# A two-layer hybrid decoder trunk: the next layer's weight loads and first tiles moved into the gated embedding, and attention's logits issued one double at a time

## The chip, the cores and the metric

The kernel runs on the 8 cores of one Trainium2 chip. Each core computes one of the 8 batch entries with the same program; no data passes between cores. The metric is the device time in microseconds of the slowest core, and lower is better. The engines of a core are named as in the profile: PE is TensorE (its weight loads are PEld), DVE is VectorE, ACT is ScalarE, POOL is GpSimd, SP is SyncE. SP and POOL only start transfers here, apart from a few memsets on POOL.

## The reference

```
for i in range(DEPTH):                                  # DEPTH = 2
    xn = rmsnorm(h, pre_mix_g[i])
    gq, gk, gv, gg, glr, dq, dk, dv = split(xn @ w_in[i])
    log_a = log_sigmoid(glr @ w_gla_a2[i] + b_gla_a[i]) / GLA_TAU
    o_gla = rmsnorm(gla_branch(gq, gk, gv, log_a), gla_norm_g[i]) * silu(gg)
    outs, lses = dilated_branch(dq, dk, dv, rel_bias, dil) for dil in (1, 4, 16)
    o_dil = sum(softmax(lses) * outs)
    h = h + rmsnorm(concat(o_gla, o_dil) @ w_out[i], post_mix_g[i])
    xn = rmsnorm(h, pre_mlp_g[i])
    f = square(relu(xn @ w_mlp_in[i])) @ w_mlp_out[i]
    h = h + rmsnorm(f, post_mlp_g[i])
    h = h + sigmoid(h @ w_ple_gate[i]) * (p[i] @ w_ple_proj[i])
```

A sequence has 2048 positions of width 1024. The mixer has 4 gated-linear-attention heads and 8 heads of causal dilated attention with a band of 128 keys, for dilations 1, 4 and 16, which share one bias table. The last line is the gated per-layer embedding, called the gated embedding below.

## The kernel before, in words

All instructions are written out by hand, engine by engine, in the five functions `pe`, `act`, `dve`, `pool` and `sp`; what stands first on an engine runs first, and waits on semaphores are the only order between engines. Each layer has six stages: `front` (scaled tiles of `h`, turned, times the attention values' weights `wbV`), `gla`, `dilated`, `out_proj`, `mlp` and `ple`. A tile is 128 positions; there are 16.

**The gated embedding, `ple`.** For each tile t PE multiplies the turned tile `hT` by `wgt` (16 matmuls of 512 columns) and then the turned embedding `pT` by `wpp` (4 matmuls), ACT takes the sigmoid into `sgm` (L1157), and DVE multiplies (L1471) and adds to `h` (L1473). At the start of the stage DVE still has the last 8 tiles of the MLP's residual to do (`residual`, L1434 and L1437). A turned tile comes from a transposing DMA on SP's queue (`turned`, L1608) with four buffers. SP's queue also stores each finished tile of `h` to `h_between` (L1676), in order: the transposition of tile t+4, then a wait until DVE has finished tile t, then the store of tile t, and so on. ACT sums squares of finished tiles (`squares_next`, L893) and takes the roots in two parts (`roots_next`, L899 and L901), tiles 0 to 11 at t = 13 and tiles 12 to 15 at the start of the next layer.

**The turn of the layer.** DVE scales tiles 0 and 1 of the next layer into `xsM` at t = 14, tiles 2 and 3 at t = 15 (`scaled_next`, L1211), and the others in the next layer's `front`, each ahead of the cast of one tile of values (L1185). SP transposes tiles 0 and 1 into `xnT` before the store of tile 15 and the rest after it (`turned_next`, L1601). POOL loads `wbV` for the next layer when the residual is done (L1576), and then, in `gla_first`, waits for all of the gated embedding (`v_ple`), sets the ones in `Vst` (L1502), clears `wa2` (L1505) and loads `wglr`, `wa2`, `wbB` and `wbA` (L1506 to L1511). `wpp`, `pT0` and `pT1` lie in the space of `wbA` and `wbB` (`wb_base`), which is why that space is free only at the end of the stage. POOL's loads convert f32 in HBM to bf16 in SBUF.

**Attention, `dilated`.** Work comes in 76 doubles x: a chunk of 512 queries of both heads of a pair against one kind of key block (`DOUBLES`, 19 for each of 4 pairs). PE writes the bias of a double to PSUM (`biases`, L644), adds the logits (`products`, L666), ACT takes the exponential (L1012) into one of four buffers `ebf`, and PE multiplies by the values (`weighted`, L705) for each of the two heads, `(x, 0)` and `(x, 1)`. Kind 4 is dilation 16, kinds 0 and 1 are dilation 1, kinds 3 and 2 dilation 4. The outputs of kinds 0, 1, 3 and 2 of a chunk add up in one PSUM bank for each head: that is a unit. There are three such banks in turn, so the bank of a new target is the one of three targets before (`bank_free`). When a unit ends, DVE adds the dilation-16 part for numerators (L1372) and sums (L1375), ACT takes the inverse of the sums (L1020, L1023), and DVE multiplies the two into `mixT` (`mix`, L1383).

A step b of the loop handles doubles x = 2b and 2b+1:

```
biases(x); biases(x + 1); products(x); products(x + 1)
weighted(x - 2, 0); weighted(x - 1, 0)
if b in PROJ_AT: project(...)
weighted(x - 2, 1); weighted(x - 1, 1)
```

`project` (L620) is 8 matmuls that compute a quarter of the next pair's queries or keys; the table `PROJ_AT` says at which steps its 24 calls stand. Both logit tiles have one PSUM buffer for even x and one for odd x, so `biases(x)` waits for the exponential of x-2. DVE's step has the same shape: it starts with `behind`, which is the `mix` of a unit that ended two steps earlier, then takes the heads 0 of the step, the projection, and the heads 1.

## Time and profile before

| | us |
|---|---|
| median of the 3 runs shown | 1864.84 |
| lowest and highest of them | 1827.81 and 1906.0 |
| profiled execution, its own time | 1823.99 |
| its span on the slowest core (core 0) | 1822.9 |
| spans of the 8 cores | 1811.4 to 1822.9 |
| PE busy in the span | 1719.1 (94%) |
| DVE, ACT, POOL busy | 892.4, 839.1, 107.1 |

The times are of whole executions, so the profiled one has its own time (1823.99) beside the span that its trace covers. Times in the trace count from the start of the span. Layer 0's attention runs from about 200 to 344 us, its gated embedding from 842 to 918, the second layer's `front` to 966, its attention from 1103 to 1247, and its gated embedding from 1746 to the end. The granted clock (PEclk) is 1.00 when PE gets its full 2.4 GHz, and 0.50 at 1.2 GHz.

### The profile page before, as it was taken

To read this page: it belongs to the slowest core of one execution; us is meant where nothing else is said; L and a number is where in the kernel's file an instruction comes from. 1 tells how busy PE (TensorE), PEld (TensorE's weight loads), DVE (VectorE), ACT (ScalarE), POOL (GpSimd) and SP (SyncE) were. 2 spreads that over 40 slices of the span, in tenths; PEclk is the share of its full clock that TensorE was granted. 3 is DMA by queue.
4 is the path that set the end of the run, shared out by engine and by line. 5 is a ranking of instruction groups with operands and counts; after the bars stand their busy time and mean duration, and the time that the engine had idled before them with its cause. 6 is when DMAs were issued, how large, how long until landed. Compare 5 with 4: busy or idle time off the path is not lost.

```text
span 1822.9 us, 32429 instructions; the slowest of 8 cores (1811.4 to 1822.9 us)
## 1 busy us (share of the span) xinstructions
PE 1719.1 (94%) x11635; PEld 854.0 (47%) x11824; DVE 892.4 (49%) x1197; ACT 839.1 (46%) x1416; POOL 107.1 (6%) x118
## 2 busy tenths in 40 slices
PE   5999998899999999999969999989999999999998
PEld 2444566544444444444424455655444444444443
DVE  4557766684510155006565586767844002550075
ACT  7457666764411244016624586767544013440063
POOL 3000000000000000100030000000000000001000
PEclk9999999999999999999989999999999999999999
DMA  9903425855594465666896042267365755557675
GB/s 229 151 1 48 106 54 102 176 136 70 72 133 73 70 81 81 93 100 103 225 163 134 1 81 72 71 112 214 73 80 79 116 78 83 71 74 105 99 147 165
DMA packets 241227, 188.03 MB, mean 103 GB/s; under 512 B 139824, under 2 KB 226096, under 8 KB 240816
## 3 DMA queue, kind: packets, MB, share of 16 engines
q0 software_dynamic: 89776, 94.08, 36.6%
q1 hardware_dynamic: 151296, 91.85, 20.1%
q8 instruction: 100, 1.64, 0.4%
q14 instruction: 55, 0.45, 0.1%
HBM read 235.95 MB, written 23.07 MB: 142 GB/s over the span
## 4 chain that ended last, share of the span: by engine, by line
PE 83%; DVE 4%; issue 4%; DMA 4%; ACT 4%; DVEq 0%; ACTq 0%; SPq 0%; POOL 0%; POOLq 0%
PE pp L383 39%; PE pp L793 22%; PE pp L745 6%; PE pp L620 4%; PE pp L705 3%; PE pp L666 2%; PE pp L644 2%; PE pp L582 1%; DVE tmp L1434 1%; PE pp L565 1%; DMA wbV<-w_in 1%; ACT ebf L1012 1%; DMA xnT<-xsM 1%; DVE h L1437 1%; DMA wbA<-w_mlp_out 1%
## 5 line engine op out<-in xcount | busy, mean ns | idle before, releaser
L1449 DVE SCALAR_TENSOR_TENSOR hidT<-pp,sqr 128x512 bf16<-128x512 f32 x256 | 175.3, 690 | 413.8 <-ACT sqr L1092 413.6
L1092 ACT ACTIVATE sqr<-pp 128x512 f32<-128x512 f32 x256 | 152.8, 597 | 237.4 <-PE pp L383 207.7
L793 PE MATMUL pp<-wbA,hidT 128*128 128x512 bf16 x1002 | 222.5, 379 | 1.7 <-DMA wbA<-w_mlp_out 0.6
L793 PE MATMUL pp<-wbB,hidT 128*128 128x512 bf16 x1004 | 222.6, 379 | 1.3 <-DMA wbB<-w_mlp_out 0.2
L383 PE MATMUL pp<-x2T,wbA 128*128 128x512 bf16 x1006 | 222.7, 379 | 0.9
L383 PE MATMUL pp<-x2T,wbB 128*128 128x512 bf16 x1002 | 222.1, 379 | 1.2
L1112 ACT COPY fbuf<-pp 128x512 f32<-128x512 f32 x64 | 37.2, 581 | 382.3 <-PE pp L793 382.3
L1012 ACT ACTIVATE ebf<-pp 128x1024 bf16<-128x1024 f32 (+1 forms) x152 | 145.6, 1008 | 89.5 <-PE pp L666 88.4
L793 PEld LDWEIGHTS pp<-wbA,hidT 128*128 128x128 bf16 x1024 | 100.2, 98 | 121.5 <-issue 1.0
L793 PEld LDWEIGHTS pp<-wbB,hidT 128*128 128x128 bf16 x1024 | 99.9, 98 | 121.5 <-issue 1.1
L383 PEld LDWEIGHTS pp<-x2T,wbA 128*128 128x128 bf16 x1024 | 100.2, 98 | 120.8
L383 PEld LDWEIGHTS pp<-x2T,wbB 128*128 128x128 bf16 x1024 | 100.2, 98 | 120.8
L1434 DVE SCALAR_TENSOR_TENSOR tmp<-fbuf,rstd,gbc 128x1024 f32<-128x1024 f32 x32 | 41.1, 1284 | 214.9 <-ACT rstd L1129 195.9
L383 PE MATMUL pp<-wgt,hT 128*128 128x512 bf16 x506 | 117.1, 383 | 5.7 <-DMA hT<-xsP 2.9
L705 PE MATMUL pp<-ebf,Vn 128*128 128x128 bf16 x1200 | 94.0, 224 | 23.7 <-DVE sums L1375 14.1
L745 PE MATMUL pp<-wout,mixT 128*128 128x512 bf16 x500 | 109.9, 379 | 0.7
L705 PEld LDWEIGHTS pp<-ebf,Vn 128*128 128x128 bf16 x1200 | 74.0, 100 | 44.1 <-issue 27.2
L383 PEld LDWEIGHTS pp<-wgt,hT 128*128 128x128 bf16 x512 | 50.3, 99 | 67.7 <-issue 9.1
L383 PE MATMUL pp<-wbV,xnT 128*128 128x512 bf16 x249 | 63.8, 409 | 16.7 <-DMA xnT<-xsM 14.0
L745 PEld LDWEIGHTS pp<-wout,mixT 128*128 128x128 bf16 x512 | 50.0, 98 | 60.0
L1157 ACT ACTIVATE sgm<-pp 128x512 f32<-128x512 f32 x64 | 37.7, 597 | 54.1 <-PE pp L383 44.8
L383 PE MATMUL pp<-xnT,wbB 128*128 128x512 bf16 x252 | 60.1, 379 | 1.3 <-ACT glrT L905 1.0
(148 smaller groups left out, 2101.8 us busy)
## 6 DMA issues: line engine op xcount, KB each, us to landing
h<-x SPq DMA_DIRECT2D x32, 512.0 KB, 12.2
wbA<-w_mlp_in POOLq DMA_DIRECT2D x16, 1024.0 KB, 11.4
wbB<-w_mlp_in POOLq DMA_DIRECT2D x16, 1024.0 KB, 11.1
wbA<-w_mlp_out POOLq DMA_DIRECT2D x16, 1024.0 KB, 10.2
wbB<-w_mlp_out POOLq DMA_DIRECT2D x16, 1024.0 KB, 10.3
Vn<-v_natural SPq DMA_DIRECT2D x16, 768.0 KB, 6.0
h_between<-h SPq DMA_DIRECT2D x16, 512.0 KB, 3.1
h<-h_between SPq DMA_DIRECT2D x16, 512.0 KB, 13.3
```

The costliest lines, as they stand in the source:

```text
L383: ins = nc.tensor.matmul(ps, lhsT=lhs_list[i], rhs=rhs_list[i], start=(i == 0), stop=(i == n - 1))
L620: ins = nc.tensor.matmul(bank(7), lhsT=wbs[j % 2][:, dc, pr * 128:(pr + 1) * 128], rhs=xnT[:, dc, tsl], start=(dc == 0), stop=(dc == 7), s ...
L644: nc.tensor.matmul(bank(2 * (g % 2) + hh)[64 * kh:64 * kh + 64, lo:512], lhsT=ident[rows, rows], rhs=biasM[rows, kind, pr, kh, :].unsqueez ...
L705: ins = nc.tensor.matmul(oc, lhsT=vt, rhs=ebf[:, (l * NX + x) % NE, hh * 512 + i * 128:hh * 512 + (i + 1) * 128], start=first, stop=(i == ...
L745: ins = nc.tensor.matmul(PP[t % 4][:, nb_ * 512:(nb_ + 1) * 512], lhsT=mixT[:, kc, t * 128:(t + 1) * 128], rhs=wout[:, kc, nb_ * 512:(nb_ ...
L793: ins = nc.tensor.matmul(bank(OB[tt]), lhsT=hidT[:, blk * 8 + fc, tt * 128:(tt + 1) * 128], rhs=wb[:, fc, :], start=(blk == 0 and fc == 0) ...
L1012: act_(out=ebf[:, g % NE, :].rearrange("p (h q) -> p h q", h=2)[:, :, lo:512], in_=PP[g % 2][:, :].rearrange("p (h q) -> p h q", h=2)[:, : ...
L1092: act_(out=sqr[:, q % 2, :], in_=bank(HB[q % 4]), func=AF.Square).then_inc(a_hsq, 1)
L1112: nc.scalar.copy(out=fbuf[:, tt, ch * 512:(ch + 1) * 512], in_=bank(OB[tt])).then_inc(a_fb, 1)
L1157: act_(out=sgm[:, t % 2, nb_, :], in_=bank((t % 2) * 2 + nb_), func=AF.Sigmoid).then_inc(a_sg, 1)
L1434: v.scalar_tensor_tensor(out=tmp4[:, :], in0=fbuf[:, i % 8, :], scalar=rstd[:, i % 8:i % 8 + 1], in1=gbc[:, 0, :], op0=ALU.mult, op1=ALU.m ...
L1449: v.scalar_tensor_tensor(out=hidT[:, fb * 4 + q // 2, (q % 2) * 512:(q % 2 + 1) * 512], in0=bank(HB[q % 4]), scalar=0.0, in1=sqr[:, q % 2, ...
```

## The change

In the gated embedding of a layer that has a successor: POOL loads `wglr`, `wa2` and `wbB` of the next layer as soon as the down projection is through, and `wbA` when tile 7's projections are done; the ones in `Vst` still wait for the end. To free the space `wpp` gets a place of its own, `pT0` moves to the start of `wbA`, and `pT1` to a place in `fbuf`, so its load now waits for all residual reads (`v_est`). The roots are split 10 and 6 in place of 12 and 4, and the first part is taken at t = 11. DVE scales one tile of the next layer in each of t = 12 to 15, and SP transposes tiles 0, 1 and 2 at t = 13, 14 and 15, each ahead of the store of tile t.

In attention of both layers: `products(x)` comes ahead of `biases(x + 1)`; the projections leave out steps 7, 17, 18, 19 and those from 28, in place of 8, 17, 18 and those from 27; and on DVE `behind` comes after the projection.

```diff
-PROJ_AT = list(range(0, 8)) + list(range(9, 17)) + list(range(19, 27))
+PROJ_AT = list(range(0, 7)) + [8] + list(range(9, 17)) + list(range(20, 28))
...
+    wpp = at("wpp", [128, 2, D], BF16)
     sgm = at("sgm", [128, 2, 2, 512], F32)
-    wpp = nc.alloc_sbuf_tensor_at("wpp", [128, 2, D], BF16, offset=wb_base)
-    pT0 = nc.alloc_sbuf_tensor_at("pT0", [128, 2, 1024], BF16, offset=wb_base + 4096)
-    pT1 = nc.alloc_sbuf_tensor_at("pT1", [128, 2, 1024], BF16, offset=wb_base + 8192)
+    pT0 = nc.alloc_sbuf_tensor_at("pT0", [128, 2, 1024], BF16, offset=wb_base)
+    cur[0] = base + 84 * 1024
+    pT1 = at("pT1", [128, 2, 1024], BF16)
...
-        return t // 2 + 1 if l == 0 else 6 + 2 * l + (1 if t < 12 else 2)
+        return t // 2 + 1 if l == 0 else 6 + 2 * l + (1 if t < 10 else 2)
...
                     biases(x)
+                    products(x)
                     biases(x + 1)
-                    products(x)
                     products(x + 1)
...
-                roots_next(l - 1, 12, 16)
+                roots_next(l - 1, 10, 16)
...
-                if t == 13 and l + 1 < n_layers:
-                    roots_next(l, 0, 12)
+                if t == 11 and l + 1 < n_layers:
+                    roots_next(l, 0, 10)
...
-                behind(x - 6)
-                behind(x - 5)
                 if 0 < x <= NX:
                     taken(x - 2, 0)
                     taken(x - 1, 0)
                 if b in PROJ_AT:
                     project(1 + PROJ_AT.index(b) // 8, PROJ_AT.index(b) % 8)
+                behind(x - 6)
+                behind(x - 5)
...
-                if t >= 14 and l + 1 < n_layers:
-                    scaled_next(l, 2 * t - 28)
-                    scaled_next(l, 2 * t - 27)
+                if t >= 12 and l + 1 < n_layers:
+                    scaled_next(l, t - 12)
...
         def gla_first(l):
-            if l > 0:
-                nc.gpsimd.wait_ge(p_proj, l * 32)
-                nc.gpsimd.wait_ge(v_ple, l * 32)
-                nc.gpsimd.memset(Vst...).then_inc(o_one, 1)
-            else:
+            if l == 0:
                 nc.gpsimd.wait_ge(a_nss, 8)
...
             dma(out=wbB[:, :, :], in_=cols(w_in_d[l], 0, 512)).then_inc(d_wB, 16)
+            if l > 0:
+                nc.gpsimd.wait_ge(p_proj, (l * 16 - 8) * 2)
             dma(out=wbA[:, :, :], in_=cols(w_in_d[l], 512, 512)).then_inc(d_wA, 16)
+            if l > 0:
+                nc.gpsimd.wait_ge(p_proj, l * 32)
+                nc.gpsimd.wait_ge(v_ple, l * 32)
+                nc.gpsimd.memset(Vst...).then_inc(o_one, 1)
...
-            nc.gpsimd.wait_ge(p_m2, (l * 2 + 2) * 16)
+            nc.gpsimd.wait_ge(v_est, (l + 1) * 32)
             nc.gpsimd.wait_ge(d_pT, 16 * (2 * l + 1))
             dma(out=pT1[:, :, :], in_=pv[:, :, 1024:2048]).then_inc(d_pT, 16)
             if l + 1 < n_layers:
 
                 nc.gpsimd.wait_ge(v_h, l * 32 + 32)
                 dma(out=wbV[:, :, :], in_=cols(w_in_d[l + 1], 2576, 512)).then_inc(d_wV, 16)
+                nc.gpsimd.wait_ge(p_m2, (l * 2 + 2) * 16)
                 gla_first(l + 1)
...
-                if l + 1 < n_layers and t == 15:
-                    turned_next(l, 0)
-                    turned_next(l, 1)
+                if l + 1 < n_layers and t >= 13:
+                    turned_next(l, t - 13)
                 nc.sync.wait_ge(v_ple, l * 32 + 2 * t + 2)
...
-                        for u in range(2, 16):
+                        for u in range(3, 16):
                             turned_next(l, u)
```

How it moves instructions, at three places. POOL, from the end of layer 0's down projection into the second layer, before (line numbers are those of the kernel before; `Vst` is the values' tile with its ones, `wa_75` is `wa2`):

```order
56 L1572 DMA pT_100<-p 128x2x1024
57 L1576 DMA wbV<-w_in 128x8x512
58 L1502 MEMSET Vst 128x64x64
59 L1505 MEMSET wa_75 128x1024
60 L1506 DMA wglr<-w_in 128x8x32
61 L1509 DMA wa_75<-w_gla_a 16x256 x4
62 L1510 DMA wbB<-w_in 128x8x512
63 L1511 DMA wbA<-w_in 128x8x512
64 L1523 MEMSET qgz 64x2x2048
```

and the same place after the change (its lines are one to three further down in the file):

```order
56 L1574 DMA pT_100<-p 128x2x1024
57 L1578 DMA wbV<-w_in 128x8x512
58 L1501 MEMSET wa_75 128x1024
59 L1502 DMA wglr<-w_in 128x8x32
60 L1505 DMA wa_75<-w_gla_a 16x256 x4
61 L1506 DMA wbB<-w_in 128x8x512
62 L1509 DMA wbA<-w_in 128x8x512
63 L1513 MEMSET Vst 128x64x64
64 L1525 MEMSET qgz 64x2x2048
```

The memset that waits for the end of the stage stood ahead of the four kinds of loads and now stands behind them.

SP's queue at the end of layer 0's gated embedding (`hT` is the turned tile of the stage, `xnT` that of the next layer, `h_between` the store), before:

```order
64 L1608 DMA_TRANSPOSE hT_94<-xsP1_96 128x8x128
65 L1676 DMA h_between<-h 128x1024 x4
66 L1601 DMA_TRANSPOSE xnT_57<-xsM0_84 128x8x128
67 L1601 DMA_TRANSPOSE xnT_57<-xsM1_85 128x8x128
68 L1676 DMA h_between<-h 128x1024
69 L1601 DMA_TRANSPOSE xnT_57<-xsM2_86 128x8x128
70 L1601 DMA_TRANSPOSE xnT_57<-xsM3_87 128x8x128
```

and after:

```order
64 L1611 DMA_TRANSPOSE hT_94<-xsP1_96 128x8x128
65 L1678 DMA h_between<-h 128x1024 x2
66 L1604 DMA_TRANSPOSE xnT_57<-xsM0_84 128x8x128
67 L1678 DMA h_between<-h 128x1024
68 L1604 DMA_TRANSPOSE xnT_57<-xsM1_85 128x8x128
69 L1678 DMA h_between<-h 128x1024
70 L1604 DMA_TRANSPOSE xnT_57<-xsM2_86 128x8x128
71 L1678 DMA h_between<-h 128x1024
72 L1604 DMA_TRANSPOSE xnT_57<-xsM3_87 128x8x128
```

Three transpositions for the next layer now stand one by one between the last stores, in place of two after the fourth of them.

DVE in layer 0's attention, steps 7 and 8 (`kT` is the cast of a projection, `mixT` the `mix`, `nums` and `sums` the taking of a unit's end), before:

```order
185 L1354 CAST kT<-pp 128x512
186 L1383 TENSOR_TENSOR mixT<-nums,inv 128x512
187 L1372 TENSOR_TENSOR nums<-pp,acc_0_55 64x512
188 L1375 TENSOR_TENSOR sums<-pp,acc_0_55 64x512
189 L1372 TENSOR_TENSOR nums<-pp,acc_0_55 64x512
190 L1375 TENSOR_TENSOR sums<-pp,acc_0_55 64x512
```

and after:

```order
185 L1373 TENSOR_TENSOR nums<-pp,acc_0_55 64x512
186 L1376 TENSOR_TENSOR sums<-pp,acc_0_55 64x512
187 L1355 CAST kT<-pp 128x512
188 L1384 TENSOR_TENSOR mixT<-nums,inv 128x512
189 L1373 TENSOR_TENSOR nums<-pp,acc_0_55 64x512
190 L1376 TENSOR_TENSOR sums<-pp,acc_0_55 64x512
```

The `mix` no longer stands ahead of the head-0 sums, and a projection's cast now lies between the two heads of this unit's end.

## Rows read from the trace of the kernel before

**Rows 1.** The page's first part: busy time and share of the span.

```profile
PE 1719.1 (94%) x11635; PEld 854.0 (47%) x11824; DVE 892.4 (49%) x1197; ACT 839.1 (46%) x1416; POOL 107.1 (6%) x118
```

**Rows 2.** PE's waits: line, waited for, us in total, times, longest.

```profile
PE pp L705 <- DVE sums L1375: 14.1, 9, 2.1
PE pp L383 <- DMA xnT<-xsM: 14.0, 2, 9.1
PE pp L644 <- ACT ebf L1012: 8.0, 15, 0.8
PE pp L705 <- issue: 6.3, 4, 2.3
```

**Rows 3.** PE's timeline at the turn: start, us, instruction [idle before <- releaser].

```profile
873.29 5.30 PE L383 MATMUL pp<-wgt,hT 128*128 128x512 bf16 x16 [2.91 <-DMA hT<-xsP]
...
923.21 13.07 PE L383 MATMUL pp<-wbV,xnT 128*128 128x512 bf16 x47 [4.91 <-DMA xnT<-xsM]
945.37 19.36 PE L383 MATMUL pp<-wbV,xnT 128*128 128x512 bf16 x78 [9.09 <-DMA xnT<-xsM]
```

**Rows 4.** Windows there: length, busy by engine; last PEclk, DMA share, GB/s.

```profile
936.30:945.40 9.10, 0.03 (x1) 0.06 (x2) 2.24 (x3) 0.00 (x0) 2.70 (x1) 0.63 1.20 175
949.40:965.00 15.60, 15.23 (x70) 6.72 (x69) 11.63 (x15) 0.00 (x0) 0.00 (x0) 1.00 0.92 208
```

**Rows 5.** POOL's timeline there.

```profile
842.51 0.70 POOL L1572 DMA_DIRECT2D pT<-p  x1 [12.48 <-PE pp L793]
859.55 0.90 POOL L1576 DMA_DIRECT2D wbV<-w_in  x1 [16.34 <-DVE h L1437]
...
930.99 0.90 POOL L1511 DMA_DIRECT2D wbA<-w_in  x1
```

**Rows 6.** Landing of transpositions: hT 865:880, 890:903; xnT 931:945, 945:960.

```profile
DMA to landing us min/median/max: 7.6/8.4/8.6
...
DMA to landing us min/median/max: 3.0/3.1/3.4
...
DMA to landing us min/median/max: 8.3/13.7/15.2
...
DMA to landing us min/median/max: 3.0/3.1/8.3
```

**Rows 7.** SP's timeline: two issues of transpositions in loaded stretches.

```profile
876.04 4.38 SPq L1608 DMA_TRANSPOSE hT<-xs  x1
...
933.58 7.72 SPq L1601 DMA_TRANSPOSE xnT<-xsM  x1
```

**Rows 8.** DVE's timeline: two tiles of the gated embedding, two of the front.

```profile
905.03 0.69 DVE L1471 TENSOR_TENSOR sgm<-pp,sgm 128x512 f32<-128x512 f32 x1 [1.43 <-PE pp L383]
...
909.35 0.69 DVE L1471 TENSOR_TENSOR sgm<-pp,sgm 128x512 f32<-128x512 f32 x1 [1.43 <-PE pp L383]
...
951.64 1.28 DVE L1211 SCALAR_TENSOR_TENSOR xsM<-h,rstd,gpre 128x1024 bf16<-128x1024 f32 x1
...
953.43 1.28 DVE L1211 SCALAR_TENSOR_TENSOR xsM<-h,rstd,gpre 128x1024 bf16<-128x1024 f32 x1
```

**Rows 9.** PE's timeline in layer 0's attention: steps 8, 19 and 20.

```profile
231.57 0.63 PE L644 MATMUL pp<-biasM,ident_sb 64*64 64x512 bf16 x8
...
235.17 0.38 PE L705 MATMUL pp<-ebf,Vn 128*128 128x128 bf16 x4 [1.73 <-DVE sums L1375]
...
272.31 0.41 PE L644 MATMUL pp<-biasM,ident_sb 64*64 64x512 bf16 x4
...
277.37 0.63 PE L644 MATMUL pp<-biasM,ident_sb 64*64 64x512 bf16 x8
```

**Rows 10.** Window over that attention's steps 27 to 38, columns as in rows 4.

```profile
303.00:342.00 39.00, 28.45 (x616) 21.86 (x615) 24.46 (x34) 27.89 (x32) 3.50 (x4) 0.91 0.80 110
```

**Rows 11.** ACT's timeline there: the exponentials of two steps.

```profile
323.98 1.94 ACT L1012 ACTIVATE ebf<-pp 128x1024 bf16<-128x1024 f32 x2 [0.94 <-PE pp L666]
326.87 1.94 ACT L1012 ACTIVATE ebf<-pp 128x1024 bf16<-128x1024 f32 x2 [0.96 <-PE pp L666]
```

More of the change, by code:

```diff
@@ L1498, in gla_first @@
         def gla_first(l):
-            if l > 0:
-                nc.gpsimd.wait_ge(p_proj, l * 32)
-                nc.gpsimd.wait_ge(v_ple, l * 32)
-                nc.gpsimd.memset(Vst[:, :, :].rearrange("p t (i o e) -> p (t i) o e", o=3, e=64)[:, :, 1, :], 1.0).then_inc(o_one, 1)
-            else:
+            if l == 0:
                 nc.gpsimd.wait_ge(a_nss, 8)
```

1 line of the change is left out of this document (added).

## The prediction

> **What bounds the kernel now.** I read the page first: PE is busy 94% of the span [rows 1], so only PE's idle time and its slow stretches can be won. Next come PE's waits [rows 2]. Four of them belong to this change: 14.1 us on DVE's sums and 8.0 us on the exponential, both in attention; 14.0 us on the transposed `xnT` at the turn of the layer; and 6.3 us under "issue", which the profile gives no releaser for. Then PE's timeline at the turn [rows 3]: the gated embedding ends at about 918.3, PE idles 4.91 us until 923.21, works to 936.3, idles 9.09 us, and ends the front at about 965. The windows [rows 4] show that in the second gap the 16 DMA engines are full (share 1.20), and that PE's clock falls: it is granted 0.63 on average there, between its two levels of 1.2 and 2.4 GHz, and comes back only after matmuls have run again. Last, attention's tail [rows 10]: in 39 us PE is busy 28.45 at a clock of 0.91, ACT 27.89, DVE 24.46. No engine is full, so a chain of waits between them sets the time.
>
> **The turn of the layer.** Before, tile 0 was scaled only after tile 14 was done, so its transposition landed 4.9 us after PE ran out. Now tiles 0 to 2 are scaled at t = 12 to 14 and turned before the last store. The 4.91 us go, less about 0.6 for the last sigmoid, which PE still waits for: start at 918.9. What is late next is tile 3: it is scaled behind tile 15's last adds on DVE, and its transposition stands behind the store of tile 15. DVE was done with tile 15 at about 922.7, with two scalings of 1.28 [rows 8] between; now one lies between before the last adds and one after, so tile 15 is done at 921 and tile 3 is scaled at 922.3, lands 3.5 us later at 925.8, and PE, through with tiles 0 to 2 (1.73 us each) at 924.1, waits 1.7. From there DVE sets the pace: a scaling and a cast come every 1.79 us [rows 8], against 1.73 on PE. Tiles 4 to 15 follow in 12 x 1.79 = 21.5, so tile 15 lands at 947.3, and its matmuls end at 949. Before, the front ended at 965.
>
> This rests on transpositions landing in 3 to 4 us. In the second gap they took 8.3 to 15.2 us; after it 3.1 us as a median [rows 6]. The heavy ones lie beside the loads of `wbB` and `wbA`, issued up to 930.99 [rows 5]. Those loads leave this stretch, so the 9.09 us gap and the slow clock behind it go with them. I take 949.5: a gain of 15.5 us. Bounds: 4.3 if only the first gap goes, 16.5 if all goes well.
>
> **What the loads cost where they go.** From 857.8 POOL issues `pT1` (before at 842.51), from 859.55 `wbV` as before [rows 5], and at about 864 `wbB`; `wbA` follows when tile 7's projection is done, near 885. Each MB took 11 to 17 us, so the engines stay loaded from 858 to about 900, where before only `wbV` was. Beside `wbV` transpositions of `hT` landed in 8.4 us as a median, and without a load in 3.1 [rows 6]; PE waited 2.91 us for one, and its next 16 matmuls took 5.30 at the lower clock [rows 3], where they take 3.62. A tile takes PE 4.32 us (905.03 to 909.35, [rows 8]) and `hT` has four buffers, so from the end of one gate to the need for its successor in the same buffer there are 4 x 4.32 - 3.6 = 13.7 us. A landing of 8.4 to 10.7 fits in that. What may not fit is SP's queue: a transposition's issue took up to 4.38 us there [rows 7], and with the store's 0.5 that is 4.9 per tile against 4.32. Over about six more loaded tiles 0.6 x 6 = 3.6 us pile up, against some 3 us of room. I take 2 us lost; the lower bound is 0, the upper 30 (below).
>
> A rule of the Trainium skill bears on this. "DMA: Bandwidth & Descriptors", section "Queues, rings and completion order", says that each DMA engine takes turns between its queues packet by packet. By that rule a second load queued behind the first on POOL's queue would not slow SP's transpositions further, it would only make the slow stretch longer, and I would take 0 in place of 2. The landings of up to 15.2 us, with two loads queued, against at most 8.6 with one [rows 6], speak against leaning on it.
>
> DVE has 1.43 us free per tile late in the stage [rows 8], and one scaling takes 1.28, so t = 12 to 15 just fit. The roots move from t = 13 to 11 with both table loads and cost ACT the same. The Vst memset does not move in time. `pT1` is needed at t = 8 (about 884) and lands by 870. In the second layer only `pT1` moves, from 1746.70 to about 1762, beside transpositions that had no stall: 0, at most 3 lost.
>
> **Attention, per layer.** (a) Steps 7 and 8. Step 8 ran from 231.57, and step 9 began 3.91 us later, though it had no projection: PE waited 1.73 for the head-0 sums, which stood behind a `mix` [rows 9]. A step with a projection takes about 3.75, one without needs 2.05 of PE. Now step 7 has none, and no unit ends in it, and step 8's projection (1.67) covers the sums. 7.65 for both becomes 5.9: gain 1.7. (b) Step 19 took 272.31 to 277.37, 5.06 [rows 9]; without its projection about 2.6 by PE and ACT: gain 2.5. Its place, step 27, took 3.91 with another wait of 1.73, and with the projection 3.75. (c) The tail, steps 28 to 38. ACT idles 0.94 and 0.96 us ahead of a step's exponentials when no inverse fell in between [rows 11]: PE issued both biases, and the second waited for the exponential of x-1, so the logits of x were late. Now `products(x)` runs under that exponential. ACT had about 8.5 us of such gaps in steps 28 to 38. A step then costs PE 2.05 against two exponentials of 1.82 on ACT and every second step 1.74 for an inverse, 5.4 in two steps where 6.4 was measured. With five such pairs 5 us go. The head-0 sums ahead of `mix` take off 1.5 us more, and about 1.5 stays with the "issue" waits, which I expect to remain: gain 5. Where units end in step 10, `mix` used to fit in a hole ahead of the sums and now stands before the head-1 sums that PE waits for: cost 1. The interleaving itself costs nothing, since two doubles' biases take twice what one's do.
>
> Sum: 1.7 + 2.5 + 5 - 1 = 8.2 per layer, 16.4 in both. By bounds: nothing if each gap returns as another wait; 12 per layer if nearly all of ACT's gaps in the tail go (8.5 of its 39 - 27.89 = 11.1 idle, [rows 10]) and step 10 costs half a us: 1.7 + 2.5 + 8.5 - 0.5.
>
> **The sum.** -15.5 + 2 + 0 - 16.4 = -30. The profiled execution took 1823.99, so on its scale 1794. The lowest of the three runs shown is 3.8 above that and their median 1864.84 is 41 above; the measure of before scatters more than this change is worth. I place the forecast beside the lowest run: **1798 us**. A median that scatters as the one shown could stand at 1835.
>
> **The rivals.**
> - *Slower: SP's queue chokes in the gated embedding.* The mechanism is the issue of a transposition growing to the 7.72 us seen beside two queued loads [rows 7]. Then each tile costs 7.72 + 0.33 on SP against 4.32, 3.7 us for each of about 8 tiles from 862 to 902: +30. With the front's 15.5 won and attention's gain at its low end of 3 per layer: -15.5 + 30 - 6 = +8.5, 1832 on the profile's scale, 1836 beside the lowest run. It decides from an issue above about 4 us on most loaded tiles. For it: the two rows. Against: there the transpositions came back to back, here one per 4.32 us, and 4.38 was the most beside `wbV`.
> - *Attention gives nothing.* The waits on sums and exponentials go and others take their place (head-1 sums behind `mix`, "issue"). For it: DVE was busy 24.46 of 39 us and `mix` waits for ACT in either order. Against: ACT's gaps follow directly from the order of PE. -13.5: 1810, on the runs' scale 1814.
> - *The front keeps its second gap*, because the transpositions themselves fill the engines (share 0.92 with no load beside, [rows 4]). Then -4.3 + 2 - 16.4 = -19: 1805, or 1809. Against: in that very window PE ran without a gap.
> - *The tail becomes ACT's alone.* 12 per layer, all "issue" waits gone too and the clock at 1.00: -15.5 + 2 - 24 = -37.5: 1786, or 1790.
>
> **Chances.** Forecast 0.42, attention nothing 0.19, second gap 0.10, ACT alone 0.22, slower 0.07. Two per cent is about what a measurement of this kernel tells from no change, 36.5 us here. Faster by more than that comes from the ACT case's better half and the forecast's upper edge: 0.27. Slower by over 2% needs the choke at its full price with no gain elsewhere: 0.03. Within 2%: 0.70. The range reaches from 1780 (the ACT case with the timed scale's spread) to 1840 (the choke, and a scattered median).
>
> **What would show it.** In the trace after: `wbV` matmuls of the second layer start within 1 us of the last `pT` matmuls, go on with one wait of 1 to 2 us, and PEclk stays 1.00 there; the front takes 31 us. `hT` transpositions land in 8 to 11 us from 860 to 900, and PE's waits on them sum to 3 to 6 us. "L705 <- DVE sums" falls from 14.1 to under 5, ACT's gaps of 0.95 in the tail to under 0.4, and layer 0's attention from 144 us to 136. It is wrong if `hT` waits exceed 10 us, if the front is over 36 us, or if the tail keeps its length with new waits.

## The result

| | median us | lowest to highest | ratio of the kernel to the one before, 95% interval |
|---|---|---|---|
| before, run beside it | 1828.28 | 1824.21 to 1906.0 | |
| after | 1818.38 | 1817.3 to 2015.26 | 0.9953 [0.9941, 0.9966] |

The change makes the kernel 0.5% faster, some 8.6 us, within the 2% that the forecast called no change. The forecast was 1798, 20 us lower, and the gain is under a third of the 30 us that its terms add up to. Comparisons leave disturbed runs out; the high ends in the tables are such runs.

The profiled execution took 1817.38 us, its span 1816.3 on core 5. To see where the time went I cut each core's span at marks that any kernel here has: the first exponential of an attention, the first `wout` matmul, the first `wgt` and the last `wpp` matmul of a gated embedding, and the first `wglr` matmul behind the front. Means over the 8 cores, worked out from the traces:

| stage | before | after | difference | forecast |
|---|---|---|---|---|
| attention of layer 0 | 141.4 | 136.8 | -4.6 | -8.2 |
| gated embedding of layer 0 | 74.6 | 88.6 | +14.0 | +2 |
| turn of the layer and front | 48.9 | 33.2 | -15.7 | -15.5 |
| attention of the second layer | 142.6 | 139.4 | -3.2 | -8.2 |
| gated embedding of the second layer | 71.5 | 71.6 | 0 | 0 |

The other stages agree within 0.2 us. So the front gave what was forecast, the loads took nearly all of it back a stage earlier, and attention gave half of what was forecast.

The page of the kernel after, first part (compare [rows 1]):

```profile
PE 1729.4 (95%) x11824; PEld 857.3 (47%) x11824; DVE 894.3 (49%) x1197; ACT 841.6 (46%) x1416; POOL 107.2 (6%) x118
```

PE's busy times can't be set side by side, as the page of before holds 189 matmuls fewer (x11635). PE's waits, columns as in [rows 2]:

```profile
PE pp L384 <- DMA hT<-xsP: 11.8, 2, 8.6
PE pp L706 <- DVE sums L1376: 10.3, 6, 2.1
PE pp L645 <- ACT ebf L1013: 8.7, 17, 1.7
PE pp L706 <- issue: 5.6, 5, 2.6
...
PE pp L384 <- DMA hT<-xs: 2.1, 1, 2.1
...
PE pp L384 <- DMA xnT<-xsM: 1.4, 2, 1.0
```

The 14.0 us on `xnT` are 1.4 now. In their place stand 13.9 us on `hT`, the operand of the gated embedding. The sums cost 10.3 after 14.1, the exponentials 8.7 after 8.0. PE's timeline from the gated embedding through the turn (compare [rows 3]):

```profile
874.60 6.50 PE L384 MATMUL pp<-wgt,hT 128*128 128x512 bf16 x16 [8.57 <-DMA hT<-xsP]
...
888.41 3.61 PE L384 MATMUL pp<-wgt,hT 128*128 128x512 bf16 x16 [2.13 <-DMA hT<-xs]
...
900.42 5.30 PE L384 MATMUL pp<-wgt,hT 128*128 128x512 bf16 x16 [3.22 <-DMA hT<-xsP]
...
928.41 3.61 PE L384 MATMUL pp<-wbV,xnT 128*128 128x512 bf16 x16 [0.24 <-issue]
932.42 1.89 PE L384 MATMUL pp<-wbV,xnT 128*128 128x512 bf16 x8 [0.40 <-DMA xnT<-xsM]
936.53 5.34 PE L384 MATMUL pp<-wbV,xnT 128*128 128x512 bf16 x24 [2.22 <-DVE Vst L1186]
942.91 17.43 PE L384 MATMUL pp<-wbV,xnT 128*128 128x512 bf16 x80 [1.04 <-DMA xnT<-xsM]
```

Both gaps of [rows 3] at the turn are gone (4.91 and 9.09 are now 0.24 and 1.04). Three waits for `hT` have come, 13.92 us, where before there was one of 2.91. Sixteen matmuls take 6.50 and 5.30 us behind two of them, against 3.61: 4.6 us of low clock, 1.7 before. Together (13.92 - 2.91) + (4.6 - 1.7) = 13.9, against a difference of 14.2 between this core's stage, 90.8 us, and that of core 0 before, 76.6.

POOL's timeline of the kernel after (compare [rows 5]), then SP's (compare [rows 7]):

```profile
853.94 0.70 POOL L1574 DMA_DIRECT2D pT<-p  x1 [28.24 <-DVE tmp L1435]
855.21 0.90 POOL L1578 DMA_DIRECT2D wbV<-w_in  x1 [0.57 <-DVE h L1438]
...
859.82 0.94 POOL L1506 DMA_DIRECT2D wbB<-w_in  x1
886.86 0.90 POOL L1509 DMA_DIRECT2D wbA<-w_in  x1 [26.09 <-PE pp L384]
```

```profile
858.02 3.80 SPq L1611 DMA_TRANSPOSE hT<-xsP  x1
861.91 3.78 SPq L1678 DMA_DIRECT2D h_between<-h  x1
865.85 6.15 SPq L1611 DMA_TRANSPOSE hT<-xsP  x1
...
873.30 7.13 SPq L1611 DMA_TRANSPOSE hT<-xs  x1
```

`pT1` and `wbV` go out 1.3 us apart, where before they were 17 us apart, and the small loads and `wbB` follow within 4.6 us. All of them leave only when DVE is through with the residual, 16 to 22 us after the down projection's end at 837.4, since they stand behind `pT1` and `wbV` on POOL. The transposition issued at 858.02 landed at 874.36, 16.3 us later, just after `wbV` (873.55); the one of 873.30 at 888.17, just after `wbB` (887.50). The trace's summary of the transpositions of `hT` from 853 to 905 (compare [rows 6]):

```profile
DMA to landing us min/median/max: 3.8/12.2/16.3
```

How much time such a landing has is in the same rows. PE wanted this tile at 874.60 - 8.57 = 866.03, so there were 8.0 us from issue to need, and the landing took 16.3. In the trace of before the same tile went out as late (SP's timeline, core 0):

```profile
861.88 0.33 SPq L1676 DMA_DIRECT2D h_between<-h  x1
862.36 2.53 SPq L1608 DMA_TRANSPOSE hT<-xsP  x1
```

PE wanted it at 873.29 - 2.91 = 870.38 [rows 3], again 8.0 us after the issue. It landed at 873.05, 10.7 us after it. The gate that frees its buffer had ended at 855.5, but the transposition stands on SP's queue behind the store of tile 1, and that store waits for DVE.

Three windows, columns as in [rows 4]: attention's steps 27 to 38 in layer 0 (compare [rows 10]), the whole gated embedding of layer 0, and that of the second layer:

```profile
301.30:337.80 36.50, 29.42 (x628) 22.18 (x626) 24.90 (x36) 29.74 (x33) 3.51 (x4) 0.95 0.83 117
837.40:928.20 90.80, 74.71 (x321) 31.87 (x319) 55.78 (x74) 54.61 (x90) 7.16 (x10) 0.92 0.85 175
1739.50:1811.00 71.50, 69.67 (x321) 30.90 (x319) 53.16 (x72) 37.64 (x59) 0.70 (x1) 1.00 0.64 167
```

The second layer's gated embedding, which has no weights to load, already keeps the 16 DMA engines at a share of 0.64 with transpositions, stores and `pT1`. The trace of before has it too (0.62 over 1746 to 1817, with 166 GB/s); the forecast left it out.

### The profile page after: what moved, and what is told of

It reads as the page before. It is cut to its first block, busy times and chain, and to the rows that moved or that the text cites. A ratio compares the mean times of both kernels' runs of the same rounds, so it can differ in the third digit from the quotient of the medians.

```text
span 1816.3 us, 32620 instructions; the slowest of 8 cores (1804.9 to 1816.3 us)
## 1 busy us (share of the span) xinstructions
PE 1729.4 (95%) x11824; PEld 857.3 (47%) x11824; DVE 894.3 (49%) x1197; ACT 841.6 (46%) x1416; POOL 107.2 (6%) x118
## 4 chain that ended last, share of the span: by engine, by line
PE 84%; DVE 4%; issue 3%; ACT 3%; DMA 3%; SPq 2%; DVEq 0%; ACTq 0%; POOL 0%; POOLq 0%
PE pp L384 39%; PE pp L794 23%; PE pp L746 6%; PE pp L621 5%; PE pp L706 4%; PE pp L645 2%; PE pp L667 2%; PE pp L583 1%; SPq L1611 1%; DVE tmp L1435 1%; PE pp L566 1%; DMA wbV<-w_in 1%; ACT ebf L1013 1%; DVE h L1438 1%; DMA hT<-xsP 1%
## 5 line engine op out<-in xcount | busy, mean ns | idle before, releaser
L384 PE MATMUL pp<-wgt,hT 128*128 128x512 bf16 x512 | 120.3, 390 | 16.3 <-DMA hT<-xsP 11.8
L706 PE MATMUL pp<-ebf,Vn 128*128 128x128 bf16 x1200 | 93.9, 226 | 17.2 <-DVE sums L1376 10.3
L645 PE MATMUL pp<-biasM,ident_sb 64*64 64x512 bf16 (+1 forms) x608 | 61.9, 396 | 10.1 <-ACT ebf L1013 8.7
## 6 DMA issues: line engine op xcount, KB each, us to landing
h<-h_between SPq DMA_DIRECT2D x16, 512.0 KB, 13.9
```

Of the source, the lines that this page charges most:

```text
L384: ins = nc.tensor.matmul(ps, lhsT=lhs_list[i], rhs=rhs_list[i], start=(i == 0), stop=(i == n - 1))
L645: nc.tensor.matmul(bank(2 * (g % 2) + hh)[64 * kh:64 * kh + 64, lo:512], lhsT=ident[rows, rows], rhs=biasM[rows, kind, pr, kh, :].unsqueez ...
L706: ins = nc.tensor.matmul(oc, lhsT=vt, rhs=ebf[:, (l * NX + x) % NE, hh * 512 + i * 128:hh * 512 + (i + 1) * 128], start=first, stop=(i == ...
```

## The experiments

Each is compared with runs of the kernel before on the same chip. The chips differ a little (with e5 to e8 the MLP stages were some 2 us longer in every kernel), so kernels of different groups are compared by ratio and by stage. All the stages in one place, means over the 8 cores:

| kernel | ratio, 95% interval | gated embedding, layer 0 | turn and front | attention, layer 0 | attention, second |
|---|---|---|---|---|---|
| before | 1 | 74.6 | 48.9 | 141.4 | 142.6 |
| after | 0.9953 [0.9941, 0.9966] | 88.6 | 33.2 | 136.8 | 139.4 |
| e1 | 0.9956 [0.9941, 0.9970] | 74.2 | 49.5 | 138.4 | 139.3 |
| e2 | 0.9945 [0.9925, 0.9964] | 81.9 | 35.8 | 138.1 | 139.9 |
| e3 | 0.9950 [0.9934, 0.9965] | 89.0 | 33.0 | 137.3 | 137.0 |
| e4 | 0.9995 [0.9980, 1.0010] | 90.3 | 32.9 | 141.5 | 142.4 |
| e5 | 0.9947 [0.9929, 0.9965] | 83.1 | 40.1 | 138.7 | 139.3 |
| e6 | 0.9974 [0.9964, 0.9984] | 71.8 | 54.0 | 137.1 | 139.6 |
| e7 | 0.9933 [0.9916, 0.9951] | 86.7 | 33.1 | 136.9 | 139.7 |
| e8 | 0.9942 [0.9926, 0.9959] | 87.3 | 33.4 | 136.5 | 137.3 |
| e9 | 0.9927 [0.9914, 0.9940] | 74.7 | 40.9 | 137.9 | 139.4 |
| e10 | 0.9910 [0.9897, 0.9923] | 74.9 | 40.9 | 137.6 | 137.4 |
| e11 | 0.9991 [0.9964, 1.0017] | 90.4 | 33.0 | 139.0 | 140.1 |
| e12 | one run, 1838.87 us | 80.6 | 33.3 | 136.4 | 138.3 |
| e13 | 0.9898 [0.9879, 0.9918] | 75.7 | 34.2 | 136.6 | 137.6 |
| e14 | 0.9971 [0.9955, 0.9987] | 81.5 | 41.0 | 137.4 | 138.4 |

A stage of attention scatters by about 2.5 us from core to core, so a mean of eight is good to about 1. The nine kernels whose attention is written as in the kernel after (after, e1, e2, e5, e6, e7, e9, e12, e14) show it: 136.4 to 138.7 us in layer 0 and 138.3 to 139.9 in the second.

### e1: the attention parts alone

The kernel before with the new projection slots, `biases` and `products` interleaved, and `behind` after the head-0 sums; nothing else.

> Only the attention part of the change; the gated embedding and the turn are as before. If the parts are independent, layer 0's gated embedding is 74 to 75 us and the turn with the front 49 us as before, both attentions are as short as with the whole change (about 137 and 139.5 us against 141.5 and 142.5), and the time is 8 us under before, which means that the loads' move gave nothing in sum. The rival is that attention's gain came in part from the earlier loads (another DMA pattern ahead of it in the second layer): then the second attention stays at 142 or more and the time is 4 us under before.

Median 1820.88 (1819.08 to 1963.2). The ratio is that of the whole change. Attention gives all of the net gain; the loads and the turn cancel out (+14.0 and -15.7).

### e2: wbB and wbA let go at tile 11

```diff
+                nc.gpsimd.wait_ge(p_proj, (l - 1) * 32 + 24)
             dma(out=wbB[:, :, :], in_=cols(w_in_d[l], 0, 512)).then_inc(d_wB, 16)
             if l > 0:
-                nc.gpsimd.wait_ge(p_proj, (l * 16 - 8) * 2)
+                nc.gpsimd.wait_ge(p_proj, (l - 1) * 32 + 24)
```

> The whole change, but wbB and wbA are held until tile 11's projections are done. Theory 1 (the queued loads of 1 MB each keep the transpositions of hT from landing): the gated embedding falls from 88.6 to 76 to 79 us, since pT1 and wbV are still there, the turn with the front stays at 33 to 35, and the time is 8 to 12 us under the changed kernel. Rival (the scalings, the roots at t = 11 and the transpositions for the next layer at t = 13 to 15 lengthen the stage): it stays above 86 us and the time is that of the changed kernel.

Median 1816.55 (1814.76 to 1818.29), and 6.7 us of the 14 came back in the gated embedding. By the ratios the time is only 1.5 us under the kernel after, where 8 to 12 were expected; the front took 2.6 us more. The gated embedding stayed at 81.9, above the 76 to 79 of theory 1. PE's timeline in this stretch, where now only `pT1`, `wbV` and the small loads are under way:

```profile
878.16 5.65 PE L384 MATMUL pp<-wgt,hT 128*128 128x512 bf16 x16 [10.13 <-DMA hT<-xsP]
```

The longest single wait of the study came with `wbB` and `wbA` out of the way. So the load of `pT1`, some 12 us later than in the kernel before and now beside `wbV`, is a cost (e5 takes it out by itself) that my forecast had put at 0 for both layers, after weighing it only for the second.

### e5 and e6: pT1 early again; all loads at the end

e5 puts `pT1` in the second half of `wbA`'s place, so that it is loaded right behind `pT0`; `wbA` in return waits for the last projection.

```diff
-    cur[0] = base + 84 * 1024
-    pT1 = at("pT1", [128, 2, 1024], BF16)
+    pT1 = nc.alloc_sbuf_tensor_at("pT1", [128, 2, 1024], BF16, offset=wb_base + 4096)
...
-            nc.gpsimd.wait_ge(v_est, (l + 1) * 32)
...
-                nc.gpsimd.wait_ge(p_proj, (l * 16 - 8) * 2)
+                nc.gpsimd.wait_ge(p_proj, (l - 1) * 32 + 32)
```

> The kernel after, with pT1 in the second half of wbA's place, so that its load follows pT0's at once (about 842 us, as in the kernel before) and no longer goes out beside wbV; wbA in return is loaded only when the last projection is done. Theory A (the load of pT1, 12 us later than before, together with wbV's, makes the first long wait; in e2 it was 10.1 us with no other load about): the wait of 8 to 10 us on the first hT beside wbV falls to about 3 as before, the gated embedding of layer 0 goes from 88.6 us to 78 to 82 (wbB still queued behind wbV), the front grows by 0 to 3, and the whole is 4 to 9 us under the kernel after. Rival B (the queue wbV, wbB on POOL's ring is what stalls, pT1 does not matter): the gated embedding stays at 86 to 89 and only wbA's 3 us go, which come back in the front; time as after within 2 us.

e6 holds `wbV`, and all that follows it on POOL, until the last projection.

```diff
                 nc.gpsimd.wait_ge(v_h, l * 32 + 32)
+                nc.gpsimd.wait_ge(p_proj, l * 32 + 32)
                 dma(out=wbV[:, :, :], in_=cols(w_in_d[l + 1], 2576, 512)).then_inc(d_wV, 16)
```

> The kernel after with all weight loads of the next layer (wbV, wbB, wbA, the small ones) held back until the last projection of the gated embedding: their whole price there is taken away, pT1's late load stays. Theory A: pT1 alone costs nothing, as in the second layer, so the gated embedding of layer 0 takes 71.5 to 73 us against 88.6 after and 74.5 before, PE waits under 1 us for hT. The front then waits for wbV (some 12 us) and has its slow transpositions again: turn and front 45 to 55 us. Total within 5 us of the kernel after. Rival B (the late pT1 or the next tiles' scaling on DVE at t = 12 to 15 costs some of the 14 us too): the gated embedding stays over 76 us.

Medians 1821.67 (1816.79 to 1829.15) and 1827.74 (1825.04 to 2026.51). In e5 the first wait fell to 3.92 us and the stage to 83.1, between theory A and rival B; the front paid 6.9 for `wbA`, more than the 3 expected, so the total moved by no more than the intervals. In e6 the gated embedding took 71.8 us, the second layer's figure. Its window on the slowest core, and the landing of its transpositions of `hT` from 856 to 900:

```profile
842.10:914.10 72.00, 69.79 (x321) 30.81 (x319) 55.76 (x74) 54.52 (x90) 0.70 (x1) 1.00 0.73 177
```

```profile
DMA to landing us min/median/max: 3.1/4.5/8.3
```

With the loads away, nothing of the stage's 14 us is left, nor of the 3 that `wbV` cost before: the earlier roots, the scalings at t = 12 to 15 and the late `pT1` by itself are free, and the loads as the change puts them cost 16.8. The front then waits 13.64 us for `wbV`.

### e7 and e12: smaller pieces; no stores beside the loads

e7 cuts `wbV`, `wbB` and `wbA` into four pieces of 256 KB, let go one per tile.

```diff
+        def pieces(l, j, wb, c0, sem, at):
+            for i in range(4):
+                nc.gpsimd.wait_ge(p_proj, (l - 1) * 32 + at[i])
+                if i == 3:
+                    nc.gpsimd.wait_ge(d_pc, (l - 1) * 144 + 48 * (j + 1))
+                dma(out=wb[:, 2 * i:2 * i + 2, :], in_=cols(w_in_d[l], c0, 512)[:, 2 * i:2 * i + 2, :]).then_inc(d_pc if i < 3 else sem, 16)
```

> The kernel after with the three loads wbV, wbB and wbA cut into four pieces each, one piece of 256 KB let go per tile of the gated embedding (tiles 2 to 13), so that no transposition has more than one piece ahead of it. Theory A (what costs is how much load is outstanding when a transposition is issued): transpositions land in 4 to 7 us, SP's issues stay under 3 us, PE waits under 2 us in all for hT, the gated embedding takes 72 to 75 us and the front stays at 33: 12 to 15 us under the kernel after, about 1804 in time. Rival B (the cost goes by the bytes moved in the stage, not by their bunching): still 84 to 89 us, no gain. Rival C: half, because each piece's tail still slows the issue on SP: 78 to 82 us.

Median 1821.37 (1816.92 to 1904.86), gated embedding 86.7: rival B's figure. But the test is weaker than meant. POOL came to the pieces late, behind `pT1`, and three went out at once:

```profile
859.33 0.70 POOL L1585 DMA_DIRECT2D pT<-p  x1 [28.29 <-DVE tmp L1436]
...
863.99 2.18 POOL L1504 DMA_DIRECT2D wbV<-w_in  x3
```

e12 moves the 16 stores of `h` behind the front's transpositions on SP's queue.

> The kernel after with the 16 stores of h moved behind the front's transpositions on SP's queue, so that the gated embedding's DMA engines carry transpositions and loads alone. The stores then run in the gated linear attention, which waits for them: the total is 5 to 25 us longer, and only the gated embedding is to be read. Theory A (the three loads cost 17 us there because stores and transpositions already fill the engines to a share of about 0.75, and loads of some 23 us of all 16 engines don't fit beside them): with half of that taken away the gated embedding of layer 0 takes 73 to 78 us. Rival B (transpositions suffer from the loads by themselves, whatever else moves): it stays at 83 to 89.

The gated embedding took 80.6 us. Theory A had said 73 to 78, rival B 83 to 89, and neither was met. 8 us came back with the stores gone; the other 9 that the loads cost stayed. About half of the price hangs on the stores, by their traffic or by their place on SP's queue, which this run doesn't separate. (The linear attention then waited for the stores, 167.2 us against 139.6.)

### e9 and e14: one load at a time, and where

e9 has e5's `pT1`, `wbV` as it stands, `wbB` and the small loads at the end of tile 11, and `wbA` when tile 12 of the front is scaled.

```diff
+            else:
+                nc.gpsimd.wait_ge(p_proj, (l - 1) * 32 + 24)
             nc.gpsimd.memset(wa2[:, :, :], 0.0).then_inc(o_wa2, 1)
...
+                nc.gpsimd.wait_ge(v_xs, n_xs(l - 1, 16 + 12))
+            dma(out=wbA[:, :, :], in_=cols(w_in_d[l], 512, 512)).then_inc(d_wA, 16)
```

> The kernel after with the loads let go one at a time: pT1 in the second half of wbA's place and so at about 842 us again, wbV as it stands (about 859), wbB and the small loads when tile 11's projections are done, wbA only when tile 12 of the next layer is scaled, in the middle of the front. Theory A (a load that has another behind or beside it stalls the transpositions for as long as both last; one of 1 MB alone costs about 3 us, as wbV did in the kernel before): the gated embedding of layer 0 takes 74 to 77 us (after 88.6, e2 81.9), turn and front 33 to 37, the sum of both 108 to 113 against 121.8 after and 117.6 in e2, and the time is 8 to 13 us under the kernel after. Rival B (the DMA engines have no room left in this stretch, so what is not paid in the gated embedding is paid in the front, as in e5 and e6): the sum of both stays at 117 or more.

Median 1812.85 (1811.56 to 2045.67). The gated embedding is that of the kernel before, 74.7 us, with both `wbV` and `wbB` loaded in it. The front came out at 40.9, outside the 33 to 37 expected, and the sum of both stages at 115.6, over theory A's 113 and under rival B's 117. PE's timeline on the slowest core:

```profile
872.22 5.30 PE L383 MATMUL pp<-wgt,hT 128*128 128x512 bf16 x16 [3.42 <-DMA hT<-xsP]
...
949.55 7.74 PE L383 MATMUL pp<-wbV,xnT 128*128 128x512 bf16 x24 [4.89 <-DMA xnT<-xsM]
```

The one wait at `wbV` is as before, `wbB` has none in this stage, and `wbA` (issued 938.13) costs 4.89 and then 7.74 for 24 matmuls that take 5.34 at full clock.

e14 is e9 with one line other: `wbB` leaves when `wbV` has landed.

```diff
-                nc.gpsimd.wait_ge(p_proj, (l - 1) * 32 + 24)
+                nc.gpsimd.wait_ge(d_wV, 16 * (2 * l + 1))
```

> e9 with wbB and the small loads let go as soon as wbV has landed (about 872), instead of at tile 11: the bytes of e5 in the gated embedding, one load at a time instead of two in a row on the queue. Theory Q (what stalls is a load queued behind another): the gated embedding of layer 0 takes 76 to 79 us, against 83.1 in e5 and 74.7 in e9. Theory C (what stalls is the sum of the work of the DMA engines while transpositions and stores already fill them to 0.75; queued or not doesn't matter): 82 to 85 us, as e5.

Median 1820.81 (1819.17 to 2132.38), gated embedding 81.5 us: half a us under what theory C had said, well over theory Q. The small loads `wglr` and `wa2` go out just ahead of `wbB` in both kernels, so what is called the second load is all of these together; their shares were not separated. PE's timeline:

```profile
871.39 3.61 PE L383 MATMUL pp<-wgt,hT 128*128 128x512 bf16 x16 [3.14 <-DMA hT<-xsP]
...
882.27 3.61 PE L383 MATMUL pp<-wgt,hT 128*128 128x512 bf16 x16 [2.09 <-DMA hT<-xs]
...
890.28 5.30 PE L383 MATMUL pp<-wgt,hT 128*128 128x512 bf16 x16 [3.54 <-DMA hT<-xs]
```

Queued behind `wbV` (e5) or sent after it has landed (e14), the second load costs nearly the same, 83.1 against 81.5. Sent 30 us later (e9, at 903.82, when the last transposition of `hT` has gone out at 900.93), it costs this stage nothing. What sets the price is whether transpositions that PE will need are due during the load. The same by parts, worked out from the traces, us, means over the 8 cores (e12 and e14: over the seven and the six whose records are whole). Tile 6 is the first whose transposition meets the loads; low clock is the time that the stage's gates (16 matmuls each) take over their 3.62:

| kernel | landing of tile 6 | PE's wait for it | waits for later tiles | low clock |
|---|---|---|---|---|
| before | 9.9 | 2.1 | 0.0 | 0.4 |
| after | 14.3 | 6.5 | 5.7 | 3.7 |
| e2, `pT1` late, `wbB` and `wbA` at tile 11 | 15.1 | 7.3 | 0.3 | 2.2 |
| e5, `pT1` early, `wbB` behind `wbV` | 11.2 | 3.4 | 3.8 | 3.5 |
| e6, no load but `pT1` | 6.1 | 0.0 | 0.0 | 0.0 |
| e9, `wbB` at tile 11 | 10.0 | 2.2 | 0.1 | 0.4 |
| e12, no stores | 13.0 | 4.8 | 1.6 | 2.0 |
| e14, `wbB` when `wbV` has landed | 9.6 | 1.8 | 4.8 | 2.3 |

The last three columns added to e6's 71.8 give each kernel's stage to within 1 us. From issue to need tile 6 has 8.0 us on every core of before, after, e2, e5 and e9, so any landing above that is paid. `pT1` beside `wbV` lengthens this first landing; `wbB` with it or soon after it makes the later ones late; without the stores it is these later ones that gain most. The windows of the stage in e9 and e14:

```profile
840.20:917.20 77.00, 71.42 (x321) 31.19 (x319) 55.70 (x74) 54.47 (x90) 6.25 (x9) 0.98 0.86 188
```

```profile
839.60:922.30 82.70, 71.83 (x321) 31.19 (x319) 55.74 (x74) 54.53 (x90) 5.55 (x8) 0.98 0.92 179
```

The bytes are alike (77.0 us at 188 GB/s is 14.5 MB, 82.7 at 179 is 14.8), the engines' busy time is not (0.86 x 77.0 = 66 us, 0.92 x 82.7 = 76). So theory C's "sum of the engines' work" is not the whole either: the same bytes keep the engines busy longer when a load lies beside transpositions.

### e3, e4, e8 and e11: attention's parts

e3 puts `behind` (`mix`) back ahead of the head-0 sums. e4 issues both biases before both products, as before. e8 puts `behind` after the head-1 sums. e11 has the old projection slots. All else is the kernel after.

> The whole change, but DVE's mix stands first in the step again. Theory: mix ahead of the head-1 sums costs 2.7 us in steps 10 and 11 of each layer, so these come back (step 12's exponentials start 47.4 us after the first with the change, 44.7 then), while step 8 loses little because the projection covers it; in sum each attention is 1 to 3 us shorter than with the change. Rival: the moved mix is what gave attention's gain, and each attention is 2 to 4 us longer.

> The whole change, but both biases of a step stand ahead of both products again. Theory: the order on PE is worth ACT's gaps of 0.95 us in the tail, steps 30 to 38: each attention is 3 to 4 us longer than with the change. Rival: the gain came from the projections' slots and the mix, and each attention is the same within 1 us.

> The kernel after with mix moved behind the head-1 sums on DVE in each step of attention, so that no sum that PE waits for stands behind a mix of the same step. Theory A (in step 10 the mixes of a unit that ended hold back the head-1 sums, and PE waited 2.1 us for them, 2.7 us lost in steps 10 and 11): attention of each layer is 1.5 to 3 us shorter than after, 3 to 6 us in all. Rival (mix then stands ahead of the next step's head-0 sums, as it did before, and the same wait comes back there): attention as after within 1 us per layer.

> The kernel after with the projections in their old steps (0 to 7, 9 to 16, 19 to 26). Theory A (step 7 freed gives 1.7 us up to step 10, which the wait in steps 10 and 11 takes back, and step 19 freed gives about 1.3): attention takes 1 to 3 us more per layer than after, and the time is 2 to 5 us over the kernel after. Rival (with the products interleaved the slots no longer matter): attention within 1 us of after in both layers.

Medians 1819.73, 1829.95, 1822.94 and 1823.32. e4 came out as expected. e3 and e8 gained in the second attention alone (2.4 and 2.1 us), not in both. e11 is some 7 us over the kernel after by the ratios, more than the 2 to 5 expected, and only 2.9 of them lie in the attentions. When a step's first exponential starts, counted from step 0's, less the same in the kernel before; means over the 8 cores, layer 0 / second layer:

| up to step | after | e3 | e4 | e8 | e11 |
|---|---|---|---|---|---|
| 8 | -0.6 / -0.6 | -1.0 / -1.0 | -0.1 / -0.2 | -0.7 / -0.8 | -0.6 / -0.7 |
| 10 | -2.3 / -2.9 | -1.4 / -1.9 | -1.5 / -2.0 | -2.5 / -3.0 | -1.7 / -2.3 |
| 12 | -0.2 / -0.8 | -1.5 / -1.9 | +0.2 / -0.3 | -2.5 / -3.1 | +0.2 / +0.2 |
| 18 | -0.8 / -1.5 | -2.4 / -2.8 | +0.3 / -0.3 | -3.2 / -3.8 | -0.5 / -0.5 |
| 20 | -1.5 / -2.3 | -3.9 / -4.4 | -0.4 / -1.0 | -3.8 / -4.5 | -1.1 / -1.3 |
| 28 | -2.1 / -2.5 | -3.4 / -4.5 | -1.1 / -1.3 | -3.4 / -4.5 | -2.2 / -1.5 |
| end | -4.6 / -3.2 | -4.2 / -5.7 | +0.1 / -0.2 | -4.9 / -5.4 | -2.4 / -2.6 |

The interleaving of biases and products is what pays: without it (e4) attention is as long as before, with the other two edits in place. By itself it was not run. The slots are worth 0.7 to 2.2 us per layer by stage (e11), in part only scatter. The new place of `mix` loses its gain in steps 10 and 11. The kernel after there, PE's timeline and a window with columns as in [rows 4], then e8 on core 0:

```profile
245.23 0.72 PE L706 MATMUL pp<-ebf,Vn 128*128 128x128 bf16 x8 [2.14 <-DVE sums L1376]
245.74 3.51 PE L621 MATMUL pp<-xnT,wbA 128*128 128x512 bf16 x8
```

```profile
245.74:249.10 3.36, 3.36 (x11) 1.22 (x10) 1.26 (x3) 1.21 (x2) 0.00 (x0) 0.51 0.94 219
```

```profile
243.11 0.61 PE L706 MATMUL pp<-ebf,Vn 128*128 128x128 bf16 x8 [1.08 <-DVE sums L1376]
243.56 1.89 PE L621 MATMUL pp<-xnT,wbA 128*128 128x512 bf16 x8
```

The longer wait is 1.06 us of the difference. The projection behind it is the larger part: after 2.14 us of idling PE's granted clock was 0.51 there, the lower of its two levels, and the 8 matmuls took 3.51 us in place of 1.89.

With `mix` behind both sums the table shows 2.3 us more at step 12 in both layers, of which 2.2 are left at the end of the second and 0.3 in layer 0. But e3, the old order of `mix`, is as good at step 20. So from step 12 to step 20 the order that the change chose is the worst of the three; what the other two gain is kept in the second layer, and given back in the tail of layer 0.

### e10 and e13: the parts together

e10 is e9 with e8's order of `mix`; e13 also holds `wbA` until tile 15 is scaled (`16 + 15` for `16 + 12`).

> e9 with mix behind the head-1 sums on DVE in addition. Theory A: e9's gain over after and e8's (0.3 us in layer 0, 2.2 us in layer 1, by the steps of attention) add up: 10 to 15 us under the kernel after, 18 to 24 under the kernel before. Rival: e8's gain lies within what the cores scatter, and the time is that of e9 within 1 us.

> e10 with wbA held three tiles longer, until tile 15 of the next layer is scaled and no transposition is left to be issued after it but its own. Theory A (the wait of 4.2 us for the last xnT transpositions in e9, and the low clock behind it, are wbA's): turn and front take 34 to 37 us instead of 40.9, wbA still lands before its first matmuls, and the time is 4 to 6 us under e10's. Rival B (wbA then lands too late and delays the gated linear attention, or the stores of Vst, by as much): the front is shorter but the attention starts as late, time as e10 within 1 us.

Medians 1810.19 (1809.41 to 1811.27) and 1809.04 (1804.74 to 1809.94). e10 has its 2.0 us in the second attention over e9, and by the ratios is 7.9 us under the kernel after, where 10 to 15 were expected, and 16.5 under before, where 18 to 24 were. In e13 the front fell from 40.9 to 34.2, so those 6.7 us were `wbA`'s. But PE then waited for the load itself:

```profile
959.53 3.57 PE L383 MATMUL pp<-wbA,xnT 128*128 128x512 bf16 x8 [4.36 <-DMA wbA<-w_in]
```

The linear attention took 143.8 us against 139.5. Theory A had the front right and the time wrong (2.2 us under e10 by the ratios, for 4 to 6); rival B had the later start right, though not by as much. e13 beats both kernels: 0.9898 [0.9879, 0.9918] of before, some 19 us, and 10 under the kernel after by the ratios.

## Why the prediction was wrong, point by point

- **The loads' cost, +2: this step failed.** It cost +14.0. I had put the slack from one gate to the need of the next `hT` in the same buffer at 13.7 us and the landing at 8.4 to 10.7, and called that a fit. Both terms were mis-sized. The slack was counted from the moment the buffer is free; SP's queue gets to tile 6 some 6.9 us later, behind a store that waits for DVE, and of the 14.9 us from that gate to the need 8.0 are left. Even the trace of before did not fit: its landing of 10.7 is the one behind the wait of 2.91 in [rows 3]. The landings with the added loads came out at 12.2 in the median and 16.3 at most. The waits for `hT`, 13.9 us, passed the 10 that the forecast had named as its sign of being wrong. The runs give the parts: `pT1` beside `wbV` some 5 us (88.6 against 83.1 in e5, where `wbA` is also away), the second load 7 (e14 against e9), `wbV` alone 3, which was paid before too.
- **The rule I weighed.** [Rows 6] had landings of up to 15.2 us beside two loads, and I leaned away from 0 only as far as 2. The runs show that queued or not is the smaller matter: e14 and e5 differ by 1.6 us, while one more load costs 6.8 even when nothing is queued behind another. The Trainium skill's page "DMA: Bandwidth & Descriptors", section "Queues, rings and completion order", says that the engines take turns between queues packet by packet. No run here shows that turn taking by itself. The step that I drew from it, that a longer loaded stretch costs no more than a short one, fell: in e14 three transpositions came later than PE needed them, in e9 one.
- **The choke of SP's queue** was a rival at +30. Its mechanism was there in part: issues of 6.15, 7.13 and 7.01 us, and 3.78 for a store that took 0.33 before. Its own condition, above about 4 us on most loaded tiles, was met on three or four tiles, not on eight. It had no part in when tile 6, the longest wait, was sent: 6.9 us after its buffer was free, as before. It had one in the wait of 2.13 for tile 8, which was sent at 873.30, 12.4 us after its buffer was free.
- **pT1, 0**: right for the second layer (71.6 against 71.5), and not worked out for layer 0, where it collides.
- **The turn, -15.5**: -15.7. The start within 1 us of the last `pT` matmuls came (0.24), and PE stayed at full clock (16 matmuls in 3.61). The one wait of 1.7, for tile 3's transposition, came as three: 0.40 for tile 2's transposition, 2.22 ahead of tile 3 for the casts of `Vst`, which stand on DVE behind tile 15's adds and two scalings, and 1.04 for tile 6's transposition.
- **Attention, -8.2 per layer**: -4.6 and -3.2. (a) Steps 7 and 8, 1.7: measured 1.7 and 2.3 from step 8 to 10. Step 10, +1: the wait was foreseen, the low clock behind it was not, and the size was 2.1 in both layers. (b) Step 19, 2.5: measured 0.7 and 0.8 from step 18 to 20, and e11, with the projection still in step 19, loses nothing there against the kernel after; behind the freed step PE waited 1.65 for an exponential. The sums, forecast under 5 in PE's waits, came to 10.3. (c) The tail, 5: 2.5 in layer 0 and 0.7 in the second. ACT's busy time in the tail's window rose only from 27.89 in 39 us to 29.74 in 36.5, and its gaps did not fall under 0.4. The timeline of ACT shows what stood in for 0.94 and 0.96 of [rows 11]:

```profile
319.60 1.94 ACT L1013 ACTIVATE ebf<-pp 128x1024 bf16<-128x1024 f32 x2 [1.26 <-PE pp L667]
322.82 3.95 ACT L1013 ACTIVATE ebf<-pp 128x1024 bf16<-128x1024 f32 x4 [1.28 <-PE pp L667]
```

  Two steps' exponentials run back to back (x4), then one gap is longer than either was: the gaps were merged, and only part was removed. What makes PE late ahead of the 1.26 was not tested, so why the tail gave less than 5 stays open beyond this.
- **The sum.** The miss of 20 us is 12 in the loads and 3.6 + 5.0 in the two attentions.
